# Forgetting attention: row sums added on GpSimd in float32, two value banks, values two steps behind

### What does this kernel compute?

```python
def fox_core(q, k, v, Fq, Fk, qpos, kpos):
    s = jnp.einsum('bqhd,bkhd->bhqk', q, k).astype(jnp.float32) * ATTN_SCALE
    s = s + (jnp.swapaxes(Fq, 1, 2)[..., :, None] - jnp.swapaxes(Fk, 1, 2)[..., None, :])
    causal = kpos[None, :] <= qpos[:, None]
    s = jnp.where(causal, s, -jnp.inf)
    p = jax.nn.softmax(s, axis=-1)
    return jnp.einsum('bhqk,bkhd->bqhd', p.astype(v.dtype), v)
...
        mix = jnp.concatenate([fo * jax.nn.silu(fz), so * jax.nn.silu(sz)], axis=-1)
        hp = hp + jnp.einsum('bsn,nd->bsd', mix, w_out0)
```

### What was edited?

The matmuls with ones leave the prompt steps of the forgetting heads. GpSimd adds both `abuf` tiles of a step into one float32 tile of 128 x 512; at the end of a half it splits the sum into a bf16 part and the bf16 of the rest, and one pair of matmuls with ones (a new tile "R" in banks 0 to 2, three steps behind the scores) adds these over the partitions. Reciprocal, division and gating follow that tile. Value matmuls alternate between banks 6 and 7 from half to half and run two steps behind the scores (one before). ScalarE takes a step's exponentials at the place of the value step two behind, after this step's woven tiles, and waits also for GpSimd's additions of two steps before. Streams keep their own sums.

```diff
@@ the plan
-    lag_ = 2 if m_ else 1
+    lag_ = 2
...
+                k_, hh_, b_, pp_ = steps_[s_ - lag_ - 1] if s_ > lag_ else ("c", 0, 0, 0)
+                if not m_ and k_ == "p" and pp_ == (7 if b_ else 3):
+                    ev_.append(new_tile("R", g_, hh_, b_))
@@ buffers
+        wsum = {g: (mixT[:, 6:8, :] if g < 7 else KT[0]).rearrange("p a b -> p (a b)")[:, 0:2048] for g in range(NSB, 8)}
+        wsum_f = {g: wsum[g][:, 0:1024].bitcast(F32) for g in wsum}
+        wsum_hi = {g: wsum[g][:, 1024:1536] for g in wsum}
+        wsum_lo = {g: wsum[g][:, 1536:2048] for g in wsum}
@@ def pe_tile(pe, T)
+            if kind == "R":
+                pe.wait_ge(f_s, FOX_SUMMED[fox_half(g, hh, i)])
+                pe.matmul(out=bk[:, :], lhsT=ones_b, rhs=wsum_hi[g], start=True, stop=False)
+                pe.matmul(out=bk[:, :], lhsT=ones_b, rhs=wsum_lo[g], start=False, stop=True).then_inc(s_pt, 1)
+                return
@@ def dve_tile(dve, T)
+            if kind == "R":
+                k = fox_half(g, hh, i)
+                dve.wait_ge(f_r, k + 1)
+                if k:
+                    dve.wait_ge(f_g, k)
+                dve.tensor_tensor(out=quot, in0=banks[6 + k % 2][:, :], in1=recip, op=ALU.mult).then_inc(f_o, 1)
+                out = mixT[:, GROUPS[g][1] + hh, i:i + 512]
+                wait_gates(dve, g, (hh,), gate_chunks(i))
+                dve.wait_ge(f_o, k + 1)
+                dve.tensor_tensor(out=out, in0=quot, in1=out, op=ALU.mult).then_inc(f_g, 1)
@@ def act_tile(act, T)
+            elif kind == "R":
+                k = fox_half(g, hh, i)
+                act.wait_ge(s_pt, T + 1)
+                if k:
+                    act.wait_ge(f_o, k)
+                else:
+                    act.wait_ge(s_S, SUM_TOTAL)
+                act.activation(out=recip, in_=bk[:, :], func=AF.Ln).then_inc(s_ea, 1)
+                act.wait_ge(s_ea, ACT_EV[T])
+                act.activation(out=recip, in_=recip, func=AF.Exp, scale=-1.0).then_inc(f_r, 1)
@@ def act_scores_fox(act, g, s)
-                wait_values(act, *divmod(NSTEP * g + s - 2, NSTEP))
+                g2, s2 = divmod(NSTEP * g + s - 2, NSTEP)
+                wait_values(act, g2, s2)
+                if g2 >= NSB:
+                    act.wait_ge(f_s, FOX_ADDED[g2, s2])
@@ def pe_values_fox(pe, g, s)
-            if pp == 0:
-                if half_no:
-                    pe.wait_ge(f_o, half_no)
-                else:
-                    pe.wait_ge(s_so, 4 * NSB)
+            if pp == 0 and half_no == 1:
+                pe.wait_ge(s_so, 4 * NSB)
+            elif pp == 0 and half_no:
+                pe.wait_ge(f_o, half_no - 1)
...
-                pe.matmul(out=banks[7][:, lo:512], lhsT=Vg[g % 2][:, kb, hh * 128:(hh + 1) * 128], rhs=abuf[s % 2][z][:, lo:512],
-                          start=(pp == 0 and z == 0), stop=(end and z == 1))
-                ins = pe.matmul(out=banks[6][:, lo:512], lhsT=ones_b, rhs=abuf[s % 2][z][:, lo:512],
-                                start=(pp == 0 and z == 0), stop=(end and z == 1))
+                ins = pe.matmul(out=banks[6 + half_no % 2][:, lo:512], lhsT=Vg[g % 2][:, kb, hh * 128:(hh + 1) * 128],
+                                rhs=abuf[s % 2][z][:, lo:512], start=(pp == 0 and z == 0), stop=(end and z == 1))
@@ def pool_sum_fox(pool, g, s), new
+            n = NSTEP * (g - NSB) + s
+            lo = step_lo(base, pp)
+            acc = wsum_f[g]
+            p0, p1 = abuf[s % 2]
+            upto = FOX_ADDED[g, s]
+            pool.wait_ge(f_p, 2 * n + 2)
+            if pp == 0:
+                if upto > 1:
+                    pool.wait_ge(f_s, upto - 1)
+                pool.tensor_tensor(out=acc, in0=p0, in1=p1, op=ALU.add).then_inc(f_s, 1)
+            else:
+                pool.wait_ge(f_s, upto - 2)
+                pool.tensor_tensor(out=acc[:, lo:512], in0=acc[:, lo:512], in1=p0[:, lo:512], op=ALU.add).then_inc(f_s, 1)
+                pool.wait_ge(f_s, upto - 1)
+                pool.tensor_tensor(out=acc[:, lo:512], in0=acc[:, lo:512], in1=p1[:, lo:512], op=ALU.add).then_inc(f_s, 1)
+            if pp == (7 if base else 3):
+                k = fox_half(g, hh, base)
+                if k:
+                    pool.wait_ge(s_pt, ROW_TILE[k - 1] + 1)
+                pool.wait_ge(f_s, upto)
+                pool.tensor_copy(out=wsum_hi[g], in_=acc).then_inc(f_s, 1)
+                pool.wait_ge(f_s, upto + 1)
+                pool.tensor_tensor(out=wsum_lo[g], in0=acc, in1=wsum_hi[g], op=ALU.subtract).then_inc(f_s, 1)
@@ def act_window(act, g)
                 elif what == "Z":
-                    act_scores_fox(act, g, x)
+                    if x < 2:
+                        act_scores_fox(act, g, x)
...
                 elif not sb:
                     act_values_fox(act, g, x)
+                    if x + 2 < NSTEP:
+                        act_scores_fox(act, g, x + 2)
@@ def pool_window(pool, g)
+                elif what == "Z":
+                    pool_sum_fox(pool, g, x)
```

More of the change, by code:

```diff
@@ L193, in on_act @@
     kind, g, a, i = TILE[T]
-    return kind == "O" or (kind == "V" and i in NAT_OWN) or (kind == "T" and i == 1)
+    return kind in "OR" or (kind == "V" and i in NAT_OWN) or (kind == "T" and i == 1)
 DVE_EV = np.cumsum([on_dve(T) for T in range(len(TILE))]).tolist()
@@ L265 @@
            for s_, (k_, hh_, b_, pp_) in enumerate(STEPS[0]) if k_ == "p" and pp_ == (7 if b_ else 3)}
+FOX_ADDED = {}
+FOX_SUMMED = []
+ROW_TILE = []
+f_ = 0
+for g_ in range(NSB, 8):
+    for s_, (k_, hh_, b_, pp_) in enumerate(STEPS[0]):
+        if k_ == "p":
+            f_ += 2 if pp_ else 1
+        FOX_ADDED[g_, s_] = f_
+        if k_ == "p" and pp_ == (7 if b_ else 3):
+            f_ += 2
+            FOX_SUMMED.append(f_)
+            ROW_TILE += [T_ for T_, t_ in enumerate(TILE) if t_ == ("R", g_, hh_, b_)]
 KEY_TILE = {(g_, i_): T_ for T_, (k_, g_, a_, i_) in enumerate(TILE) if k_ == "O"}
@@ L682, in build_program @@
         f_v = sem("fox_values_added")
-        f_r = sem("fox_sums_act_steps")
+        f_s = sem("fox_row_sum_steps")
+        f_r = sem("fox_sums_inverted")
         f_o = sem("fox_out_divided")
@@ L1182, in pe_values_fox, with pool_sum_fox @@
                 pe.wait_ge(f_p, 2 * n + z + 1)
-                pe.matmul(out=banks[7][:, lo:512], lhsT=Vg[g % 2][:, kb, hh * 128:(hh + 1) * 128], rhs=abuf[s % 2][z][:, lo:512],
-                          start=(pp == 0 and z == 0), stop=(end and z == 1))
-                ins = pe.matmul(out=banks[6][:, lo:512], lhsT=ones_b, rhs=abuf[s % 2][z][:, lo:512],
-                                start=(pp == 0 and z == 0), stop=(end and z == 1))
+                ins = pe.matmul(out=banks[6 + half_no % 2][:, lo:512], lhsT=Vg[g % 2][:, kb, hh * 128:(hh + 1) * 128],
+                                rhs=abuf[s % 2][z][:, lo:512], start=(pp == 0 and z == 0), stop=(end and z == 1))
             ins.then_inc(f_v, 1)
+        def pool_sum_fox(pool, g, s):
+            kind, hh, base, pp = STEPS[0][s]
+            if kind == "c":
+                return
+            n = NSTEP * (g - NSB) + s
[21 more added lines that the diff above has]
+                pool.tensor_tensor(out=wsum_lo[g], in0=acc, in1=wsum_hi[g], op=ALU.subtract).then_inc(f_s, 1)
         def act_values_fox(act, g, s):
@@ L1199, in act_values_fox @@
                 act.activation(out=rowf, in_=rowf, func=AF.Exp, scale=-1.0).then_inc(f_rs, 1)
[L1200 to L1209, removed]
         def dve_values_fox(dve, g, s):
@@ L1226, in dve_values_fox @@
                 dve.tensor_tensor(out=out, in0=rowg.rearrange("p (h q) -> p h q", h=2), in1=out, op=ALU.mult).then_inc(f_gs, 1)
[L1227 to L1236, removed]
         def pe_window(pe, g):
@@ L1298, in pool_window @@
                     pool_norm0(pool, x)
-                elif what == "Z" and g < NSB:
+                elif what == "Z" and 0 <= g < NSB:
                     pool_sum_sb(pool, g, x)
+                elif what == "Z":
+                    pool_sum_fox(pool, g, x)
                 elif what == "V" and STEPS[GROUPS[g][0]][x][0] == "c":
```

### Where does the old version spend its time?

One profiled execution on the slowest core, in us unless ns is written; L12 is line 12 of the kernel. 1 busy time (PEld: TensorE's weight loads), 2 busy tenths in 40 slices (PEclk: granted clock), 3 DMA queues, 4 the chain that ended last, 5 costly groups with the idle time before them and its releaser, 6 DMA issues.

```text
span 2447.8 us, 50486 instructions; the slowest of 8 cores (2434.7 to 2447.8 us)
## 1 busy us (share of the span) xinstructions
PE 2301.0 (94%) x17866; PEld 1588.4 (65%) x17866; DVE 660.9 (27%) x1296; ACT 817.3 (33%) x2207; POOL 538.5 (22%) x607
## 2 busy tenths in 40 slices
PE   4689999999999999999979999999999999999996
PEld 3565766657666676767644488887666666665665
DVE  3541111111112444444443410004322222210114
ACT  2326555465554434343451144442000000001111
POOL 1022333223332110201110011125333333310100
PEclk9899999999999999999989999999999999999998
DMA  8672646526465454746789346555665766548453
GB/s 169 170 137 40 95 62 87 73 40 95 59 90 69 59 86 62 96 71 89 100 126 216 112 78 75 70 64 73 94 78 70 95 82 83 69 91 159 60 79 147
DMA packets 308923, 224.64 MB, mean 92 GB/s; under 512 B 22864, under 2 KB 296656, under 8 KB 303056
## 3 DMA queue, kind: packets, MB, share of 16 engines
q0 software_dynamic: 266768, 142.67, 47.7%
q1 hardware_dynamic: 41344, 77.71, 10.2%
q10 hardware_dynamic: 576, 1.04, 0.2%
HBM read 327.28 MB, written 36.73 MB: 149 GB/s over the span
## 4 chain that ended last, share of the span: by engine, by line
PE 85%; ACT 4%; DMA 4%; issue 3%; DVE 2%; SPq 0%; DVEq 0%; POOL 0%; ACTq 0%; POOLq 0%
PE bank L1670 19%; PE bank L733 14%; PE bank L740 13%; PE bank L1606 10%; PE bank L1886 8%; PE bank L1391 5%; DMA arena<-w_out 2%; DMA arena<-xall 1%; PE bank L951 1%; PE bank L705 1%; PE bank L1026 1%; PE bank L1183 1%; PE bank L1033 1%; PE bank L1185 1%; PE bank L1109 1%
## 5 line engine op out<-in xcount | busy, mean ns | idle before, releaser
L1670 PE MATMUL bank<-arena 128*128 128x368 bf16 (+1 forms) x3072 | 477.6, 317 | 0.0
L740 PE MATMUL bank<-arena 128*128 128x256 bf16 (+3 forms) x3328 | 403.3, 276 | 27.3 <-DMA arena<-w_in 12.4
L1670 PEld LDWEIGHTS bank<-arena 128*128 128x128 bf16 x3072 | 297.9, 98 | 169.4 <-issue 0.2
L740 PEld LDWEIGHTS bank<-arena 128*128 128x128 bf16 (+1 forms) x3328 | 325.3, 100 | 89.7 <-issue 37.0
L733 PE MATMUL bank<-arena 128*128 128x368 bf16 (+2 forms) x2048 | 369.0, 334 | 0.2
L733 PEld LDWEIGHTS bank<-arena 128*128 128x128 bf16 x2048 | 198.1, 98 | 142.9 <-issue 5.6
L424 POOL DMA_DIRECT2D arena<-w_in x188 | 141.5, 771 | 579.4 <-PE bank L1606 301.6
L1886 PE MATMUL bank<-arena 128*128 128x384 bf16 (+3 forms) x1728 | 254.1, 310 | 4.7 <-DMA arena<-w_out 4.7
L1606 PE MATMUL bank<-arena 128*128 128x256 bf16 (+1 forms) x2304 | 256.8, 274 | 1.7 <-DVE arena L1436 1.7
L1606 PEld LDWEIGHTS bank<-arena 128*128 128x128 bf16 (+1 forms) x2304 | 227.1, 100 | 31.1 <-issue 7.3
L1886 PEld LDWEIGHTS bank<-arena 128*128 128x128 bf16 (+1 forms) x1728 | 159.1, 100 | 99.8 <-issue 10.5
(11 more groups left out here) (181 smaller groups left out, 2367.8 us busy)
## 6 DMA issues: line engine op xcount, KB each, us to landing
arena<-w_in POOLq DMA_DIRECT2D x320, 256.0 KB, 9.2
arena<-xall SPq DMA_DIRECT2D x24, 1024.0 KB, 6.5
arena<-w_out POOLq DMA_DIRECT2D x20, 768.0 KB, 18.7
arena<-csk POOLq DMA_DIRECT2D x16, 512.0 KB, 5.9
arena<-csv POOLq DMA_DIRECT2D x16, 512.0 KB, 8.7
arena<-cfk POOLq DMA_DIRECT2D x16, 512.0 KB, 6.3
arena<-cfv POOLq DMA_DIRECT2D x16, 512.0 KB, 7.9
arena<-w_out POOLq DMA_DIRECT2D x8, 1024.0 KB, 13.0
```

The costliest lines, as they stand in the source:

```text
L740: ins = pe.matmul(out=bk[0:rows, 0:264 if n == 1 else 256], lhsT=hT[:, c, t0:t0 + rows], rhs=w[:, c, :], start=(c == 0), stop=(c == 15))
L1670: ins = pe.matmul(out=o, lhsT=slab[:, k, wc], rhs=h1T[:, k, t0:t1], start=(k == 0), stop=(k == 15))
```

### What were the times without the change?

| | before |
|---|---|
| time, median of 3 executions | 2450.79 us |
| the profiled execution's own time / span of its slowest core | 2449.35 us / 2447.8 us |
| spans of the 8 cores | 2434.7 to 2447.8 us |
| TensorE (PE) busy | 2301.0 us, 94% |
| VectorE (DVE) busy | 660.9 us, 27% |
| ScalarE (ACT) busy | 817.3 us, 33% |
| GpSimd (POOL) busy | 538.5 us, 22% |
| PE in the chain that ended last | 85% |
| TensorE's waits for other engines, 793 to 1285 us | 30.8 us |

### Faster or slower?

Slower: a run takes 1.0% more time than it did.

The changed kernel took 2473.26 us, the kernel before 2450.44 us beside it: ratio 1.0103, 95% interval 1.0074 to 1.0133, slower by about 1%, where 2430 us was forecast. Some executions of every kernel fall into a slower state with a lower clock on one die; each time from here on is the median of the others, and the ratios use those alone (with its one slow execution among four the kernel before has the median 2450.61 us). The two profiled executions are compared on core 3, on which both ran typically (before, the stretch of groups 4 to 7 lasted as long on it as on five of the other cores; its 18.8 us of loss there compare with 22 us on average over the eight).

What follows compares the result with a forecast made beforehand. TensorE was taken as the bound from 793 to about 1200 us, the VectorE, ScalarE, TensorE loop in group 7. 2450.8 - 18 - 5 + 2 = 2430 us, 2417 to 2445 in 8 of 10 cases.

Steps and rivals of the forecast that it cites:

- What TensorE no longer does in groups 4 to 6 shortens the span: Groups 4 to 6: TensorE is the bound, so 84 full matmuls fewer at 0.216 us save 18 us.
- 5 us in group 7, most from the wait for the division: Group 7: 5 us saved, as a second bank removes the 6.4 us value matmuls waited for the division.
- +2 us for division and gating behind an R tile, ahead of the join: At the end: division and gating follow GpSimd's last additions, the split and an R tile before the join, costing 2 us.
- The lag and the later exponentials add slack; nothing: Prompt steps: the lag and the later place of the exponentials add slack rather than work, so they were given nothing.
- GpSimd's additions of 1.15 us fit: GpSimd's two additions per full step, about 1.15 us each, fit some 4 us in groups 4 to 6; 46 us a group.
- the rival in which they double: All four groups: mixed-input float32 additions take 2.3 us, 80 steps lose about 1 us each, 2510 us; over 2% slower: 0.05.

### Why the prediction of a faster kernel was wrong

**The main cause.** The new chain that ends a half (two matmuls, Ln, Exp, division, gating) stood in VectorE's order ahead of the next step's subtractions, and with the values two steps behind it met a place where TensorE had nothing else to do: in each of groups 4 to 6 a wait of 3.75 us before the running stream's scores, and 3.4 us at half clock after it. With only the division and gating moved behind those subtractions the kernel took 2460.9 us instead of 2473.3, about 12 of the 23 us lost. The rest of the loss is that the removal of the matmuls with ones brought 9.5 us and not 24 (those matmuls taken out alone: 2442.3 us beside 2451.8), while the new reduction, even with its division moved, cost about 18 us (2460.9 against 2442.3), in groups 4 to 6 as well as in group 7 and its tail.

**"What TensorE no longer does in groups 4 to 6 shortens the span": the failed size.** The prediction took a stretch in which TensorE was 97.7% busy as bound by it alone, and booked 18 us. With only those matmuls removed the three groups fell by 9.6 us. TensorE waited longer for VectorE's subtractions (18.5 us for 13.9 in groups 4 to 7), and its mean clock there was 0.95 for 0.97. With the changed kernel's scores made twice, 73,728 columns more (31 us at full clock), it took 2479.7 us, only 6.5 us more, on three executions. So a removed matmul was worth 0.4 of its time at full clock (9.5 of 24.2 us), and an added one about 0.2 by the medians (6.5 of 31) and 0.3 by the length of groups 4 to 7 in the profile (10.6 of 31).

**"5 us in group 7, most from the wait for the division": wrong.** That wait of 6.4 us did vanish, but others took its place: four of 1.5 to 3.5 us before stream scores. Without the matmuls alone group 7 fell from 88.6 to 87.1 us; with the whole change it rose to 97.8 us. Without the lag, but with GpSimd's sums, it was 95.7 us.

**"+2 us for division and gating behind an R tile, ahead of the join": too small, and counted once.** From the last prompt score to the output projection it took 13.2 us for 6.5, 6.7 us more and not 2. The same chain ends all 16 halves, and the prediction priced it only at the last, the other 15 at nothing. This is the step that failed worst: it asked what the chain holds up at the end of group 7, not what stands behind it in each engine's order elsewhere, and moving two of its instructions behind the next subtractions was worth 12 us.

**"The lag and the later exponentials add slack; nothing": right alone, wrong together.** With both put into the kernel before, the time was 2450.5 us, a ratio of 0.9994. With GpSimd's sums they make the difference between 2459.1 and 2473.3 us. The stream scores' waits for VectorE's subtractions on one core show it: 5.0 us before, 7.0 with the lag alone, 9.5 with GpSimd's sums alone, 22.0 with both, 4.4 with both and the division moved. Neither part makes the long wait by itself.

**GpSimd's additions of 1.15 us fit: right.** Float32 additions with a bf16 input took 1.15 to 1.16 us, so the rival in which they double did not come about. In groups 4 to 6 the new work came to 46 us a group, as forecast. (The price of that rival, 80 full steps, was miscounted: a group has 12 steps of full width, 48 in all, or 72 by columns.) With 102 of 249 us of GpSimd work taken out of groups 4 to 7 the time was 2468.0 us, and with a third pair of weight buffers and the exponentials back at their old place 2469.2 us: 4 to 5 us under the change, neither clear of its noise.

**What stays open.** Without the lag the row sums on GpSimd cost 17 us against the kernel in which the matmuls with ones are simply missing (2459.1 and 2442.3 us). In the profiled executions, on one core, 8.6 us of this lie in group 7, 4.5 of them in its tail, and 7.7 us in groups 4 to 6. How it divides between the R tile, its place in VectorE's order and the wait for the split wasn't tried; the trace shows TensorE waiting 3.1 us in all for the split, in three waits. Nor was the moved division tried without the lag. Whether late buffers or GpSimd's additions cost a few of the 23 us is open too.

### What carries over to other kernels?

A busy share of 97% on TensorE doesn't make each removed matmul worth its time (here 0.4 of it): take the work out alone first and time that, since part of it may have covered waits for other engines. Where a reduction gets a longer chain, list what stands behind each of its instructions in every engine's order, at each place where it occurs, and put it behind the work that the busiest engine waits for next. Price two changes of order together, since a lag that is free by itself can move a chain to a place with no cover.

### What did the runs show of the hardware?

In the changed kernel TensorE's granted clock was 1.00 before and during an idle gap of 3.76 us and 0.50 from 1 to 4.4 us after the gap, although it was busy in all of that later stretch; the lower clock landed on the work behind the wait. A shorter gap did the same: without the lag, 2.35 us of idle time before a stream's scores were followed by 6.8 us at 0.50. Group 7, whose TensorE is idle 30 of 97.8 us, was granted 0.76 on average (before: 20 of 88.6 us, 0.84), and its busy time hardly fell, from 68.8 to 67.6 us, though 28 full matmuls were gone. With the same matmuls gone and nothing added the clock was 0.83 and the busy time 63.8 us.
